# When the opening of a decoder-layer kernel asks for its inputs, and idle matmuls before its first norm

## The chip, the cores and the metric

The kernel runs on all eight cores of one Trainium2 chip (two dies of four cores). Every core runs the same program on its own share of the tokens: one prompt of 2048 tokens and 16 sample sequences of 8 tokens. The metric is the device time in microseconds (us) of the slowest core. Lower is better.

## What is computed

One decoder layer, for prompt and sample with the same weights; widths are 1024 (model) and 2816 (hidden). Cut to what matters here:

```python
def layer_forward(x, conv_buf, lru_h, pool_buf, mem_k, mem_v, pos0, p):
    x = x + 0.5 * swiglu(rmsnorm(x, p['ffn1_norm']), ...)      # f1
    h = rmsnorm(x, p['mix_norm'])
    ...                                                        # RG-LRU and pooling mixer, w_in and w_out
    x = x + cross_attend(rmsnorm(x, p['xattn_norm']), mem_k, mem_v, p['xattn_wq'], p['xattn_wo'])
    x = x + 0.5 * swiglu(rmsnorm(x, p['ffn2_norm']), ...)      # f2
mk, mv = mem_kv(mem_prompt, mem_norm, xattn_wk, xattn_wv)      # for the prompt: rmsnorm(mem) @ wk, @ wv
```

A final RMSNorm follows. The keys and values of the memory (256 tokens for each prompt) are outputs as well. Activations and sums are float32, the operands of matmuls bfloat16.

## The kernel before, in words

**Tiling.** A core holds its x transposed in on-chip memory (`xT`, 128 x 17408 float32): channels on partitions, tokens along the free dimension. There are four prompt blocks of 512 tokens, A0, A1, B0 and B1, and the sample block S of 128 tokens. A block has eight chunks of 128 channels. The prompt's x is 2 MB for each block and S's 0.5 MB.

**Weights** come in slabs of 128 x 2048, float32 in memory and cast to bfloat16 on the way, into eight buffers (`NSLAB`). GpSimd asks for them (`load`, L1014 to L1019), with a wait for the buffer's last reader and for the events in `after`. A gate/up slab of f1 or f2 holds one 128-column piece of both w_gate and w_up. One such slab on one block is 16 matmuls: eight gate (`gate`, L310) and eight up; I call this a unit. The 22 slabs of an FFN go in thirds of 8, 7 and 7, each followed by four slabs of w_down. The event `("gu", F, t, fl, b)` is the end of the unit of slab fl in third t on block b.

**The opening.** SyncE asks for A0's x in four pieces of 512 KB, with the gains and small vectors behind the first piece (`setup_s`, L1033 to L1039), then at once for A1 and S (`load_x`, L1041). The strand `inputs` (L1911) orders SyncE's work: memory (`mem_in`) after unit 3 of A0, B0 and B1 after units 5 and 7 of A1, and the sample's history last. The first f1 slab is asked for at the start; the second waits for the fourth piece of A0's x.

**The norm of a block** (`fresh`, L1887): ScalarE and VectorE square the eight chunks (`squares`; L533 and L763); TensorE multiplies the squares by a matrix of 1/1024 (`norm_sum`, eight matmuls `psb<-hM,onesm`); ScalarE makes rstd = exp(-0.5 ln(...)) in two instructions (L540 and L542); VectorE writes the products x * gain * rstd to `hF` (L773) in four parts of two chunks. The first gate of a block waits for these parts one by one (`group` with `nid`).

**The memory strand** (`memory`, L1506): squares on ScalarE (L548), their sum, rstd, the products, then eight groups of matmuls for the keys with wk (`mem_k`) and eight for the values with wv (`mem_v`), each of eight matmuls of 256 columns. Results are copied out and stored by SyncE. The slabs of wk and wv stand at the head of the second stream of loads (L1937 and L1938); that stream's first load waits for unit 5 of A0.

**The order of the work.** All engines' programs come from one walk over strands (`walk`). A planner (`Conductor`, L1227) runs it once against a table of costs. It picks for each engine the strand whose events, banks and slabs are there first, by rank among those at hand; transfers are served one by one in this table. The order it finds is written out for each engine, and each engine executes its list strictly in that order. `need(engine, keys...)` only steers the planner; waits on the chip are those that the operation itself emits. In `slab_stream` (L1371) the number `depth` says how many loads of a stream may be planned before the slab of an earlier one is spent.

## Time and profile before

| | us |
|---|---|
| median of 3 runs | 1426.83 (1426.32 to 1429.49) |
| profiled execution | 1427.61 |
| its span, slowest core (core 0) | 1426.1 |
| span of the fastest core (core 7) | 1408.3 |
| TensorE (PE) busy, core 0 | 1363.3 |
| VectorE (DVE) busy | 824.7 |
| ScalarE (ACT) busy | 501.4 |
| GpSimd (POOL) busy | 143.3 |

The profile is one execution, recorded on every core; times are from the span's start. A row of a timeline gives start, duration, engine, line of the kernel, operation, output<-inputs, sizes and how many instructions are merged; in brackets the idle time of the engine before it and what ended that. PE is a matmul, PEld its weight load. SPq and POOLq rows are DMA requests as issued.

### The profile page before, as it was taken

The numbers are of one execution on the slowest core, as the hardware profiler recorded it, in microseconds if no ns is written. First come the engines' busy times: TensorE is split into PE (matmuls) and PEld (weight loads), VectorE is DVE, ScalarE is ACT, GpSimd is POOL, SyncE is SP. The second block draws the span as 40 slices with busy tenths as digits, with TensorE's granted clock in tenths as the row PEclk, the third lists the DMA queues.
The fourth block names the chain that finished last, engine by engine and source line by source line (L and its number), as shares of the span: only waits on it lengthen the run. The fifth ranks groups of instructions, "written<-read, shape, count | busy, mean of one in ns | idle before, by whom it ended". The sixth has DMA issues, their size and how long they took to land.

```text
span 1426.1 us, 23944 instructions; the slowest of 8 cores (1408.3 to 1426.1 us)
## 1 busy us (share of the span) xinstructions
PE 1363.3 (96%) x7756; PEld 670.8 (47%) x7756; DVE 824.7 (58%) x1538; ACT 501.4 (35%) x939; POOL 143.3 (10%) x303
## 2 busy tenths in 40 slices
PE   3979999998999999999999999999999999999996
PEld 1445555544445444454444444444444455555553
DVE  3634454486855677556778557576564774444446
ACT  3411140125534256254438343174254241011123
POOL 1010100001010010101011110111111100000000
PEclk9999999999999999999999999999999999999998
DMA  9479734308555474656487895987989894333303
GB/s 213 94 155 218 134 54 76 66 14 144 94 103 90 74 119 82 104 91 112 85 141 129 129 171 100 162 135 117 158 143 178 146 214 78 64 67 65 66 12 133
DMA packets 44327, 161.61 MB, mean 113 GB/s; under 512 B 5296, under 2 KB 7344, under 8 KB 42672
## 3 DMA queue, kind: packets, MB, share of 16 engines
q0 software_dynamic: 38448, 137.77, 57.6%
q1 hardware_dynamic: 5760, 22.30, 4.7%
q8 instruction: 68, 1.11, 0.3%
q14 instruction: 51, 0.42, 0.1%
HBM read 286.14 MB, written 11.67 MB: 209 GB/s over the span
## 4 chain that ended last, share of the span: by engine, by line
PE 86%; DMA 10%; issue 1%; DVE 1%; ACT 1%; POOL 0%; SPq 0%; DVEq 0%; ACTq 0%; POOLq 0%
PE psb L307 82%; PE psb L426 3%; DMA slab<-win 2%; DMA slab<-wo 2%; DMA slab<-cv 1%; DMA slab<-wk 1%; DMA slab<-wq 1%; DMA slab<-wout 1%; DMA xT<-x 1%; DMA slab<-ck 1%; DVE hF L773 1%; PE psb L458 1%; DMA R<-mem 0%; DVE xT L773 0%; PE psb L492 0%
## 5 line engine op out<-in xcount | busy, mean ns | idle before, releaser
L307 PE MATMUL psb<-hF,slab 128*128 128x512 bf16 (+1 forms) x3520 | 666.8, 348 | 4.1 <-DVE hF L773 4.1
L307 PEld LDWEIGHTS psb<-hF,slab 128*128 128x128 bf16 x3520 | 313.9, 98 | 333.7 <-issue 13.1
L307 PE MATMUL psb<-a,slab 128*128 128x512 bf16 (+1 forms) x1760 | 330.8, 347 | 1.5 <-DVE a L748 1.5
L527 ACT ACTIVATE sgt<-psb 128x512 f32<-128x512 f32 (+1 forms) x220 | 116.8, 532 | 503.9 <-PE psb L307 492.1
L740 DVE SCALAR_TENSOR_TENSOR sgt<-sgt,psb 128x512 f32<-128x512 f32 (+1 forms) x220 | 133.0, 607 | 195.3 <-ACT sgt L527 194.9
L307 PEld LDWEIGHTS psb<-a,slab 128*128 128x128 bf16 x1760 | 157.0, 98 | 163.9 <-issue 2.8
L756 DVE SCALAR_TENSOR_TENSOR xT<-psb,xT 128x512 f32<-128x512 f32 (+1 forms) x240 | 143.1, 609 | 125.4 <-PE psb L307 124.5
L748 DVE TENSOR_TENSOR a<-sgt,psb 128x512 bf16<-128x512 f32 (+1 forms) x220 | 132.3, 607 | 68.0 <-PE psb L307 55.8
L307 PE MATMUL psb<-hM,slab 128*128 128x512 bf16 x640 | 143.7, 382 | 6.6 <-DMA slab<-win 3.5
L533 ACT ACTIVATE hM<-xT 128x512 bf16<-128x512 f32 (+1 forms) x118 | 67.4, 603 | 102.0 <-DVE xT L956 46.8
L307 PEld LDWEIGHTS psb<-hM,slab 128*128 128x128 bf16 x640 | 62.4, 98 | 83.7 <-issue 11.8
L307 PE MATMUL psb<-yM,slab 128*128 128x512 bf16 x256 | 57.2, 379 | 3.9 <-DMA slab<-wo 3.8
L426 PE MATMUL psb<-yM,slab 128*128 128x512 bf16 x256 | 56.9, 379 | 2.0 <-DMA slab<-wout 1.9
L773 DVE SCALAR_TENSOR_TENSOR hF<-xT,gains_s,rstd 128x512 bf16<-128x512 f32 (+1 forms) x80 | 48.8, 665 | 12.0 <-ACT rstd L542 9.0
L307 PE MATMUL psb<-hM,onesm 128*128 128x512 bf16 (+1 forms) x136 | 32.5, 384 | 19.1 <-ACT hM L533 19.0
L773 DVE SCALAR_TENSOR_TENSOR hM<-xT,gains_s,rstd 128x512 bf16<-128x512 f32 x64 | 44.7, 746 | 6.4 <-ACT rstd L542 6.3
L1019 POOL DMA_DIRECT2D slab<-f2gu x44 | 23.2, 528 | 236.4 <-PE psb L307 226.3
L1003 DVE TENSOR_TENSOR xT<-xT,psb 128x512 f32<-128x512 f32 (+1 forms) x40 | 24.1, 607 | 35.8 <-PE psb L307 35.7
L1019 POOL DMA_DIRECT2D slab<-f1gu x44 | 23.4, 535 | 207.6 <-PE psb L307 185.5
L956 DVE TENSOR_TENSOR xT<-xT,psb 128x512 f32<-128x512 f32 (+1 forms) x40 | 24.1, 607 | 33.7 <-PE psb L426 33.7
L307 PEld LDWEIGHTS psb<-yM,slab 128*128 128x128 bf16 x256 | 24.5, 98 | 35.5 <-issue 6.9
L964 DVE TENSOR_REDUCE nmx<-psb 128x2 f32<-128x512 f32 x40 | 25.6, 684 | 26.8 <-PE psb L307 25.4
(159 smaller groups left out, 957.2 us busy)
## 6 DMA issues: line engine op xcount, KB each, us to landing
slab<-f1gu POOLq DMA_DIRECT2D x44, 512.0 KB, 6.1
slab<-f2gu POOLq DMA_DIRECT2D x44, 512.0 KB, 6.9
slab<-win POOLq DMA_DIRECT2D x30, 512.0 KB, 6.7
slab<-wout POOLq DMA_DIRECT2D x20, 512.0 KB, 6.4
slab<-wq POOLq DMA_DIRECT2D x20, 512.0 KB, 6.4
slab<-wo POOLq DMA_DIRECT2D x20, 512.0 KB, 7.1
slab<-ck POOLq DMA_DIRECT2D x16, 512.0 KB, 8.9
slab<-cv POOLq DMA_DIRECT2D x16, 512.0 KB, 8.3
```

Of the source, the lines that this page charges most:

```text
L307: ins = self.pe.matmul(out, l, r, start=(i == 0), stop=(i == len(pairs) - 1))
L426: ins = self.pe.matmul(ps[:, 0:W], v[:, k, (d % 2) * 128:(d % 2) * 128 + 128], y[:, k, 0:W], start=(i == 0), stop=(i == 7))
L527: e.activation(C.sgt[i][:, 0:W], C.psb[slot[0]][:, 0:W], AF.Tanh, scale=0.5).then_inc(*self.up("tanh", "t", F, t, fl, b))
L533: e.activation(sq[:, c, 0:W], C.X[b][:, c, :], AF.Square).then_inc(*self.up("sqa", "sq", nid, c))
L740: e.scalar_tensor_tensor(s, s, 1.0, C.psb[slot[0]][:, 0:W], ALU.add, ALU.mult).then_inc(*self.taken(slot, "s", F, t, fl, b))
L748: e.tensor_tensor(C.a[:, fl, f0:f0 + W], C.sgt[i][:, 0:W], C.psb[slot[0]][:, 0:W], ALU.mult).then_inc(*self.taken(slot, "a", F, t, fl, b))
L756: e.scalar_tensor_tensor(x, C.psb[slot[0]][:, 0:W], 0.25, x, ALU.mult, ALU.add).then_inc(*self.taken(slot, "x", F, t, b, d))
L773: ins = e.scalar_tensor_tensor(x if dst is None else dst(c), x, C.gains[:, gi, c:c + 1], rs, ALU.mult, ALU.mult)
L956: e.tensor_tensor(x, x, C.psb[slot[0]][:, 0:W], ALU.add).then_inc(*self.taken(slot, "x", "mx", b, d))
L964: ins = e.reduce_max(C.nmx[k][:, 2 * i:2 * i + 2], C.psb[slots[i][0]][:, :].rearrange("p (a m) -> p a m", a=2), axis=AX.X, negate=True)
L1003: e.tensor_tensor(x, x, C.psb[slot[0]][:, 0:W], ALU.add).then_inc(*self.taken(slot, "x", "xa", b, d))
L1019: self.pool.dma_start(out=self.C.slabs[i][:, 0:n], in_=src[:, 0:n]).then_inc(*self.dma("w%d" % i, "slab", key))
```

## The change

Four edits. The `inputs` strand asks for A1 when f1's second slab has landed, for S when A1 has landed, for memory after unit 2 of A1, for B0 when the last slab of wv has landed and for B1 when B0 has. The gains and vectors stand behind the second piece of A0 instead of the first. The third f1 slab waits for A1's x; six f1 slabs may be planned without a spent slab (`early`); the stream with wk at its head waits for the memory's landing instead of unit 5 of A0. A tile `idle` of 512 bfloat16 columns is zeroed at the start; a strand `opening` puts 30 matmuls on it at the head of TensorE's list, and 14 more follow the sum of squares of A0.

```diff
--- before.py
+++ after.py
@@ -140,6 +140,7 @@
     C.Pn = [rb(4096 + 512 * i, 1024) for i in range(2)] + [rs(1024, 1024)]
     C.PT = [rb(5120 + 512 * i, 1024) for i in range(2)] + [rs(1536, 1024)]
     C.Ob = rs(0, 1024)
+    C.idle = rs(1536, 1024)[:, 0:512]
     C.sU = r(0, 1472).rearrange("p (c s t) -> p c s t", c=4, s=16)
     C.sP = [r(1472 * (1 + i), 1472).rearrange("p (c s t) -> p c s t", c=4, s=16) for i in range(2)]
     C.sL = r(4416, 704).rearrange("p (c s t) -> p c s t", c=4, s=16)
@@ -197,6 +198,7 @@
     def full(self, slot):
         return self.S["full%d" % slot[0]], slot[1] + 1
 
+    def warm(self, n, first): pass
     def gate(self, F, t, fl, b, key, slot, nid): pass
     def up_proj(self, F, t, fl, b, key, slot): pass
     def down(self, F, t, nf, d, b, key, slot): pass
@@ -307,6 +309,14 @@
             ins = self.pe.matmul(out, l, r, start=(i == 0), stop=(i == len(pairs) - 1))
         return ins
 
+    def warm(self, n, first):
+
+        C = self.C
+        if first:
+            self.pe.wait_ge(*self.ev("idle"))
+        for i in range(n):
+            self.pe.matmul(C.psb[7][:, :], C.onesm[:], C.idle, start=True, stop=True)
+
     def gate(self, F, t, fl, b, key, slot, nid):
         C, W, f0 = self.C, WIDTH[b], FCOL[b]
         w = self.slab(key)
@@ -705,6 +715,7 @@
         e.memset(C.epsc[:], EPS)
         e.memset(C.onec[:], 1.0)
         e.memset(C.onesm[:], 1.0 / 1024.0)
+        e.memset(C.idle, 0.0).then_inc(*self.up("prep", "idle"))
         e.memset(C.pstate[:], 0.0).then_inc(*self.up("prep", "prep"))
 
     def lam(self):
@@ -1032,11 +1043,11 @@
 class SyncProgram(Program):
     def setup_s(self):
         C, e = self.C, self.sp
-        e.dma_start(out=C.xT[:, 0:1024], in_=C.x_d[:, 0:1024]).then_inc(*self.dma("xp0", "xp", 0))
-        e.dma_start(out=C.gains[:].rearrange("p a c -> p (a c)"), in_=C.gains_d).then_inc(*self.dma("const", "const0"))
-        e.dma_start(out=C.vec[:], in_=C.vec_d).then_inc(*self.dma("const", "const"))
-        for i in range(1, 4):
+        for i in range(4):
             e.dma_start(out=C.xT[:, 1024 * i:1024 * i + 1024], in_=C.x_d[:, 1024 * i:1024 * i + 1024]).then_inc(*self.dma("xp%d" % i, "xp", i))
+            if i == 1:
+                e.dma_start(out=C.gains[:].rearrange("p a c -> p (a c)"), in_=C.gains_d).then_inc(*self.dma("const", "const0"))
+                e.dma_start(out=C.vec[:], in_=C.vec_d).then_inc(*self.dma("const", "const"))
 
     def load_x(self, b, after):
         C, e = self.C, self.sp
@@ -1368,9 +1379,9 @@
     RCOL = {"A0": (0, 512), "A1": (512, 1024), "B0": (0, 512), "B1": (512, 1024), "S": (1024, 1152)}
     sgt, CB, TI, soft = Buffer([], []), Buffer([], []), Buffer([], []), Buffer([], [])
 
-    def slab_stream(loads, depth, after):
+    def slab_stream(loads, depth, after, early=0):
         for i, (key, src, n) in enumerate(loads):
-            keys = [] if i < depth else [("spent", loads[i - depth][0])]
+            keys = [] if i < max(depth, early) else [("spent", loads[i - depth][0])]
             g = yield need(POOL, *keys, *after.get(i, ()), slab=True)
             T.slabs[key] = g.slab
             E.load(g.slab, key, src, n, after.get(i, ()))
@@ -1400,6 +1411,10 @@
     def down_evict(F, t, d, b, slot):
         yield need(DVE, ("dn", F, t, b, d))
         E.down_x(F, t, d, b, slot)
+
+    def opening():
+        yield need(PE, ("idle",))
+        E.warm(30, True)
 
     def ffn_block(F, b, bi, blocks):
         fid = F[0]
@@ -1474,6 +1489,8 @@
         g = yield need(PE, *squared, banks=(kind, 1))
         slot = g.slots[0]
         E.norm_sum(nid, b, sq, slot, squared)
+        if nid == "F1A0":
+            E.warm(14, False)
         g = yield need(ACT, ("sum", nid), hold=[rs[b]])
         lo, hi = RCOL[b]
         E.norm_rstd(nid, C.rstd[:, lo:hi], hi - lo, slot, g.fr)
@@ -1911,15 +1928,13 @@
     def inputs():
         yield need(SP)
         E.setup_s()
-        yield need(SP)
-        E.load_x("A1", ())
-        yield need(SP)
-        E.load_x("S", ())
-        after = [("gu", ("f1", "A"), 0, 3, "A0")]
+        for b, after in (("A1", [("slab", (("f1", "A"), "gu", 1))]), ("S", [("xin", "A1")])):
+            yield need(SP, *after)
+            E.load_x(b, after)
+        after = [("gu", ("f1", "A"), 0, 2, "A1")]
         yield need(SP, *after)
         E.mem_in(after)
-        for b, fl in (("B0", 5), ("B1", 7)):
-            after = [("gu", ("f1", "A"), 0, fl, "A1")]
+        for b, after in (("B0", [("slab", ("wv", 3))]), ("B1", [("xin", "B0")])):
             yield need(SP, *after)
             E.load_x(b, after)
         yield need(SP)
@@ -1933,14 +1948,15 @@
     E.setup_p()
     K.begin(inputs(), (0,))
     K.begin(consts(), (0,))
-    K.begin(slab_stream(ffn_loads(), 4, {1: [("xp", 3)]}), (1,))
+    K.begin(slab_stream(ffn_loads(), 4, {1: [("xp", 3)], 2: [("xin", "A1")]}, 6), (1,))
     first_side = [(("wk", j), C.W["wk"][j], SLAB) for j in range(4)] + [(("wv", j), C.W["wv"][j], SLAB) for j in range(4)]
-    K.begin(slab_stream(first_side + side_loads(["A0", "A1", "B0", "B1"]), 3, {0: [("gu", ("f1", "A"), 0, 5, "A0")]}), (2,))
+    K.begin(slab_stream(first_side + side_loads(["A0", "A1", "B0", "B1"]), 3, {0: [("memin",)]}), (2,))
     K.begin(slab_stream(sample_loads(), 2, {0: [("dn", ("f1", "A"), 2, "S", 0)]}), (0,))
     K.begin(fresh("A0", [[("xp", c // 2)] for c in range(8)], C.hM8, hM), (0,))
     K.begin(fresh("A1", [[("xin", "A1")]] * 8, C.yM8, yM), (0,))
     K.begin(fresh("S", [[("xin", "S")]] * 8, C.hS, None), (0,))
     K.begin(memory(), (2,))
+    K.begin(opening(), (0,))
     K.begin(later(fresh("B0", [[("xin", "B0")]] * 8, C.hM8, hM), ("gu", ("f1", "A"), 1, 5, "A0"), eng=DVE), (1,))
     K.begin(later(fresh("B1", [[("xin", "B1")]] * 8, C.yM8, yM), ("gu", ("f1", "A"), 1, 6, "A0"), eng=DVE), (1,))
     for F in ORDER:
```

## Rows read from the trace of the kernel before

**Rows 1.** Page, busy time, share of the span and instructions of each engine.

```profile
PE 1363.3 (96%) x7756; PEld 670.8 (47%) x7756; DVE 824.7 (58%) x1538; ACT 501.4 (35%) x939; POOL 143.3 (10%) x303
```

**Rows 2.** View by cores: span and mean granted TensorE clock.

```profile
core 0: 1426.1 us, clock 0.994
...
core 7: 1408.3 us, clock 0.993
```

**Rows 3.** Timeline of core 0, opening.

```profile
14.66 1.15 ACT L533 ACTIVATE hM<-xT 128x512 bf16<-128x512 f32 x2 [0.89 <-DMA xT<-x]
...
16.26 1.15 ACT L533 ACTIVATE hM<-xT 128x512 bf16<-128x512 f32 x2 [0.45 <-DMA xT<-x]
...
17.66 3.57 PE L307 MATMUL psb<-hM,onesm 128*128 128x512 bf16 x8 [17.66 <-ACT hM L533]
...
22.84 5.39 DVE L773 SCALAR_TENSOR_TENSOR hF<-xT,gains_s,rstd 128x512 bf16<-128x512 f32 x8 [4.89 <-ACT rstd L542]
...
24.40 1.01 PE L307 MATMUL psb<-hF,slab 128*128 128x512 bf16 x2 [3.17 <-DVE hF L773]
...
28.38 4.28 PE L307 MATMUL psb<-hF,slab 128*128 128x512 bf16 x10 [0.31 <-DVE hF L773]
...
32.49 1.89 PE L307 MATMUL psb<-yM,onesm 128*128 128x512 bf16 x8
...
34.22 0.61 PE L307 MATMUL psb<-hS,onesm 128*128 128x128 bf16 x8
```

**Rows 4.** Waits of TensorE to 130 us, cores 0 and 7: us, times, longest.

```profile
PE psb L307 <- DMA slab<-wk: 8.7, 2, 6.2
...
PE psb L307 <- DMA slab<-wk: 5.3, 3, 2.4
```

**Rows 5.** Timeline of core 0, TensorE alone.

```profile
55.14 1.03 PE L307 MATMUL psb<-R,onesm 128*128 128x256 bf16 x8 [1.71 <-ACT R L548]
...
95.01 3.57 PE L307 MATMUL psb<-R,slab 128*128 128x256 bf16 x16 [6.16 <-DMA slab<-wk]
98.38 3.01 PE L307 MATMUL psb<-hF,slab 128*128 128x512 bf16 x8
101.23 1.91 PE L307 MATMUL psb<-R,slab 128*128 128x256 bf16 x16
...
153.33 46.07 PE L307 MATMUL psb<-hF,slab 128*128 128x512 bf16 x272
```

**Rows 6.** Core 0: 52 to 77 us (clock, DMA share, GB/s last), requests, landings.

```profile
52.00:77.00 25.00, 23.29 (x160) 12.85 (x159) 13.26 (x30) 10.75 (x23) 0.00 (x0) 1.00 0.12 22
...
77.54 1.59 POOL L1019 DMA_DIRECT2D slab<-wk  x3 [26.94 <-PE psb L307]
...
80.10 0.33 SPq L1046 DMA_DIRECT2D xT<-x  x1
...
slab<-f1d POOLq DMA_DIRECT2D x1, 512.0 KB, 6.1
...
R<-mem SPq DMA_DIRECT2D x1, 1024.0 KB, 7.0
...
slab<-wk POOLq DMA_DIRECT2D x4, 512.0 KB, 18.5
...
xT<-x SPq DMA_DIRECT2D x1, 2048.0 KB, 16.1
```

**Rows 7.** Sync queue on core 0, to 13.2 and to 16.2 us: packets, MB, share.

```profile
q1 hardware_dynamic: 761, 1.91, 50.8%
...
q1 hardware_dynamic: 913, 2.94, 60.6%
```

**Rows 8.** Timeline of core 7, TensorE alone.

```profile
91.81 3.48 PE L307 MATMUL psb<-R,slab 128*128 128x256 bf16 x16 [2.39 <-DMA slab<-wk]
```

**Rows 9.** Timeline of core 0, SyncE and VectorE: B1 asked for, B0 first read.

```profile
112.74 0.34 SPq L1046 DMA_DIRECT2D xT<-x  x1
...
196.66 1.89 DVE L763 TENSOR_TENSOR hM<-xT 128x512 bf16<-128x512 f32 x3
```

## Prediction, made before the changed kernel was run

> **What bounds the kernel now.** I read the shares of the page first: TensorE is busy for 96% of the slowest core's span [rows 1], so a microsecond comes off the end only where TensorE stands still or runs at its lower clock. The cores' view comes next: core 0 is the slowest and core 7 the fastest, 17.8 us apart [rows 2], with one program, so their differences show which stalls depend on chance. The time is core 0's, and I make the sum for it. Third, the timeline of the opening on core 0 [rows 3]. TensorE does nothing until 17.66, because the last two squares of A0's x can be taken only from 16.26, when the last of four pieces of x has landed. Then eight matmuls for the sum of squares take 3.57 us, where the same shape takes 1.89 us at 32.49: these are the two clocks, 1.2 and 2.4 GHz. From the sum's end (21.23) to 24.40 TensorE waits 3.17 us for rstd and the first two hF tiles. The eight gate matmuls follow DVE's eight products (5.39 us), still at the low clock, and the eight up matmuls too: the first unit of work (one slab on one block, 16 matmuls) ends at 32.49. At the high clock eight matmuls run from one start to the next in 1.73 us (32.49 to 34.22), so a unit is 3.46 us.
>
> Fourth, what TensorE waits for later. Core 0 waits 8.7 us for slabs of wk, core 7 5.3 us [rows 4]. The starts show what comes with it [rows 5]: after 6.16 us of standing still, 16 matmuls of 256 columns take 3.57 us instead of 1.91, and eight of 512 take 3.01 instead of 1.89. That is 1.66 + 1.12 = 2.8 us of clock. A smaller stall, 1.71 us at 55.14, is ScalarE's: its squares of the memory stand in its queue, wait for that transfer, and hold the tanh evictions behind them. From 101.23 on no row of TensorE shows a wait, up to and past the long run of 272 matmuls that starts at 153.33. So what is saved before it moves everything behind it forward.
>
> Fifth, why wk is late. The DMA engines move next to nothing from 52 to 77 (share 0.12) [rows 6], because GpSimd stands at a wait for gate/up number 5 of A0 until 77.54 and only then asks for three wk slabs, another load and, 2.56 us later, SyncE asks for 2 MB of B0's x. A slab that is nearly alone lands in 6.1 us; these wk slabs take 18.5, beside x that takes 16.1 [rows 6].
>
> **The change, part by part (core 0).**
>
> *A0's x.* A1 and S now leave the queue behind A0's last piece; the constants move behind the second piece, at no cost, as only products at 22.84 need them. By 16.2 us the sync queue had moved 2.94 MB, of which A0 and the constants are 2.14: 0.80 MB of A1 went by first. In the last 3.0 us it moved 2.94 - 1.91 = 1.03 MB [rows 7], that is 343 GB/s, so the gain is at most 0.80 MB / 343 GB/s = 2.3 us. It is at least nothing: the last two pieces came 1.60 us apart (14.66 to 16.26), and 0.52 MB in 1.6 us is 328 GB/s, nearly the whole rate, so on the DMA engine that finished last no A1 packet was in between. I take 0.5 us, near the nothing. The Trainium skill ("DMA: Bandwidth & Descriptors", Queues, rings and completion order) says that on each DMA engine descriptors are consumed in ring order; by that rule alone A1, asked for later, cannot delay A0, and this term would be 0.
>
> *Idle matmuls.* One memset on DVE ahead of its wait for x costs nothing. Thirty matmuls from about 1.7 us: if all ran at 0.43 us they would end at 14.5, ahead of the sum at 17.2, so they can't be late. Do they help the sum? They end between 8 us (30 x 0.216 = 6.5) and 14.5, so 3 to 9 us of standing still follow. A stand of 6.16 us took the clock down on core 0 [rows 5], one of 2.39 us did on core 7 [rows 8]. I take 0 for the sum, with 3.57 - 1.89 = 1.7 us as the other end. The skill ("TensorE: Matmul & The Clock Gate", Part 1) calls the throttled state the default, to which a long enough idle stretch returns the array; by that the sum stays slow.
>
> The fourteen behind the sum fill the 3.17 us wait: 3.0 us at the high clock, 6.0 at the low one. Now TensorE runs without a break from 17.2. Its first burst at the low clock, from 24.40, had turned fast by 32.49, so the clock should be up by about 25, and the fourteen end near 26. The gate catches up with DVE: its last pair can start at 28.38 as before, and with 10 matmuls of 0.216 behind it the unit ends at 30.54, not 32.49: **-1.95 us**. If zeros do not raise the clock, gate starts at 26.9 and 16 x 0.427 end at 33.7: +1.2. Ends: -1.95 and +1.2; I take the first, since nothing in a row ties the clock to values.
>
> *A1 in turn.* Slab 1 is asked for after A0's last piece as before, now alone: 6.1 us, so about 22.8. SyncE waits for it and asks for A1. Its 2 MB: memory's 1 MB took 7.0 us [rows 6], and 1 MB more at 343 GB/s is 3.1 us, with a part of the 7.0 due to slabs ahead; I take 8.5, so 31.3. GpSimd's slab 2 waits for that, with slabs 3 to 5 and the constants behind it, and S on SyncE: slab 2 at 31.3 + 6.1 + about 1 for S = 38.4. TensorE has A0 on slabs 0 and 1 (30.5 + 3.5 = 34.0 less the 0.5 of above, 33.5) and A1's sum (1.9), then waits: 38.4 - 35.4 = 3.0. A1's squares (eight of 0.6 to 0.7 on two engines) start at 31.3 and are in time. I take **+2.8**, ends 0 and +9.3 (A1 as slow as B0, 16.1 us). The two short stands may bring the clock down: **+0.8**, ends 0 and 1.7.
>
> *Memory.* Asked for behind unit 2 of A1, its transfer shows the same wait on ScalarE, but farther from the loads: **-0.9**, ends -1.7 and 0. When: 38.4 and five units (A0 on 2 and 3, A1 on 0, 1 and 2) give 55.7, and 7.0 us of transfer 62.7. Its sum, products and evictions are as many as before, only earlier. Slabs 6 and 7 go out around wk in GpSimd's queue; slab 7 may stand behind the wait for memory until 63, and is first used by unit 7 of A0, near 90 (a slab is two units of 3.46 us and 0.9 of S, 16 times 0.055 from 34.22 to 34.66: 7.8 us; seven of them from about 34).
>
> *wk and wv.* They are asked for when memory has landed, near 63, while the queue is empty, and B0's x only after wv 3. Each wk slab then lands in about 6 us; the norm of memory takes as long. The 8.7 us and the 2.8 us of clock go: **-11.5**, ends -11.5 and 0. What hid B0 and B1 still does: they are first read at 196.66 [rows 9]. Behind B0's wait on SyncE stand the stores of k and v, whose staging DVE must reuse; the plan places them, and DVE has slack.
>
> **Sum:** -0.5 - 1.95 + 2.8 + 0.8 - 0.9 - 11.5 = **-11.2 us**. The profiled execution took 1427.6 us around its span of 1426.1; that gives 1416.4. The median of the runs is 0.8 lower, so **1415.6**. Core 7, with 5.3 us of wk instead of 8.7, gains less and ends nearer to core 0.
>
> **Rivals.** *The collision moves (ends slower).* B0 and B1 now go back to back behind wv 3, some 32 us of shared engines (2 x 16.1), while slabs for the first down projections and the second third of f1 are due, 7.8 us of work apart. If the plan, which serves transfers one by one, again counts on slabs earlier than they come, the first costs what B0 costs now (11.5) and the second what core 7 waits (5.3): -11.2 + 16.8 = +5.6, 1432.4. It decides once such waits pass 11.2 us. For it: wk was just that. Against: B1 was sent at 112.74 among such loads [rows 9], and TensorE did not wait from 101.23 on. *A1's turn is long.* It lands like B0, in 16.1 us: TensorE waits 9.3, not 2.8: 1422.1. For it: B0's x took that; against: no load runs beside it here. *All of it.* A0's x gains 2.3, the sum runs fast (1.7), no wait for slab 2, memory's stall goes: -2.3 - 1.7 - 1.95 - 1.7 - 11.5 = -19.2, 1407.6. For it: 0.80 MB did go ahead. *Zeros wake nothing,* so the change doesn't do what its words say: -11.2 + 3.15 = -8.0, 1418.8.
>
> **How the numbers follow.** Forecast 0.54, within about 1412 to 1420; all of it 0.14; long turn 0.13; zeros 0.05; collision 0.14, of which some 0.03 stays faster or the same. A measurement of this kernel tells about 0.2% (2.9 us) from no change. Faster by more: 0.54 + 0.14 + 0.05 + most of 0.13 = 0.83; slower 0.11; the same 0.06. The range takes in the all-of-it and long-turn cases and leaves out the collision: 1406 to 1425. Behind the opening the written order of the whole kernel is planned anew, and small waits for slabs (1 to 3 us each) may come or go; that widens both ends by 2 us.
>
> **What would show it.** In the changed profile: the last piece of A0's x at 15.5 to 16; the sum still near 3.57 us; the first unit's end near 30; a wait for slab 2 near 36, some 3 us; DMA busy from 63 to 77; no wait for wk over 1 us, and no 256-column group of 16 over 1.95 us; the long run of 272 near 142 instead of 153. It is wrong if a new wait for f1d, f1gu or win appears while x is moving, or if wk still waits.

## The result, and the profile after

The change makes the kernel faster by less than a fifth of one per cent: the ratio to the kernel before is 0.9982, with a 95% interval from 0.9974 to 0.9990. The medians, taken side by side, are 1426.23 us after and 1429.58 us before (22 runs each). The prediction was 11.2 us faster, a ratio of 0.992. The profiled execution took 1427.68 us; its slowest core is core 5, and I read that core. In some executions a whole die ran at a lower clock; they are in no ratio given here.

The view by cores of the kernel after (span, mean granted clock), where before stands in [rows 2]:

```profile
core 0: 1421.1 us, clock 0.988
core 1: 1401.3 us, clock 0.995
...
core 4: 1405.7 us, clock 0.992
core 5: 1426.2 us, clock 0.990
```

Four cores end between 1401.3 and 1406.5 and four between 1421.0 and 1426.2, one of each kind in every pair (0 and 1, 2 and 3, and so on). The kernel before had such pairs too, 10.4 to 15.0 us apart in its profiled execution; here they are 16.6 to 20.5 apart. The gap is taken up in the last section. Next, the opening, to be held against [rows 3]. The timeline of the kernel after, core 5, all engines:

```profile
2.07 8.12 PE L318 MATMUL psb<-RS,onesm 128*128 128x512 bf16 x30 [2.07 <-DVE pstate_s L719]
...
15.51 1.15 ACT L543 ACTIVATE hM<-xT 128x512 bf16<-128x512 f32 x2 [0.61 <-DMA xT<-x]
...
16.92 3.57 PE L309 MATMUL psb<-hM,onesm 128*128 128x512 bf16 x8 [6.73 <-ACT hM L543]
...
20.29 4.12 PE L318 MATMUL psb<-RS,onesm 128*128 128x512 bf16 x14
...
27.64 5.77 PE L309 MATMUL psb<-hF,slab 128*128 128x512 bf16 x26 [0.73 <-DVE hF L784]
...
34.27 1.89 PE L309 MATMUL psb<-yM,onesm 128*128 128x512 bf16 x8 [0.87 <-ACT yM L543]
...
37.38 0.61 PE L309 MATMUL psb<-hS,onesm 128*128 128x128 bf16 x8 [1.22 <-ACT hS L543]
...
39.49 32.91 PE L309 MATMUL psb<-hF,slab 128*128 128x512 bf16 x192 [1.50 <-DMA slab<-f1gu]
```

The 30 idle matmuls take 8.12 us. That is less than 30 x 0.427 = 12.8 and more than 30 x 0.216 = 6.5: some eight ran at the low clock and the others at the high one, so zeros do raise it. TensorE then stands still for 6.73 us, and the sum runs at the low clock again, 3.57 us as before. The 14 behind the sum take 4.12 us, so they began low and ended high. The last two gate matmuls start at 27.64, and with 8 up matmuls behind them the first unit ends at 27.64 + 10 x 0.216 = 29.8, against 32.49 before. That holds for five of the eight cores. On cores 2, 4 and 7 the same 26 matmuls take 7.46 us instead of 5.77: eight more of them ran at the low clock, and 1.7 us of the gain is missing there. Then come the three new stands of A1's turn: 0.87, 1.22 and 1.50 us, 3.6 in all.

The same core later, TensorE alone, where before stands in [rows 5]:

```profile
89.33 1.91 PE L309 MATMUL psb<-R,slab 128*128 128x256 bf16 x16 [0.28 <-DMA slab<-wk]
...
111.94 1.89 PE L309 MATMUL psb<-a,slab 128*128 128x512 bf16 x8
119.78 31.99 PE L309 MATMUL psb<-a,slab 128*128 128x512 bf16 x184 [5.95 <-DVE R L804]
```

The wait for wk is down to 0.28 us, from 6.16 and 2.5, and its group of 16 runs at the high clock. But there is a wait that the kernel before did not have: 5.95 us for VectorE's line 804. That line copies the value results (`mem_vst`) into a staging tile for SyncE to store. So the next view is VectorE's own, on the same core:

```profile
119.20 0.42 DVE L804 COPY R<-psb 128x256 f32<-128x256 f32 x1 [11.68 <-DMA pmv<-R]
119.55 0.68 DVE L759 TENSOR_TENSOR a<-sgt,psb 128x512 bf16<-128x512 f32 x1
...
123.03 0.42 DVE L804 COPY R<-psb 128x256 f32<-128x256 f32 x1 [2.80 <-DMA pmv<-R]
```

VectorE stood still for 11.68 us, in the middle of its list, until a store of the values had landed. There are four staging tiles, and the fifth copy waits for the first store. The copy reads a bank of matmul results and frees it, and TensorE waits for that bank: the copy ends at 119.62 and TensorE goes on at 119.78, while the product behind the copy (`a<-sgt,psb`) ends only at 120.23. SyncE's requests on core 5 show why the store is late:

```profile
81.40 11.23 SPq L1068 DMA_DIRECT2D pmk<-R  x8
96.64 4.67 SPq L1074 DMA_DIRECT2D pmv<-R  x4
106.13 0.34 SPq L1057 DMA_DIRECT2D xT<-x  x1
119.70 8.80 SPq L1074 DMA_DIRECT2D pmv<-R  x4
```

Eight stores of keys (128 KB each, 1 MB) are asked for from 81.40 to 92.6, then four of values from 96.64. The fifth copy starts at 119.20, when the first of them has landed: it took some 22.5 us. What shared the DMA engines with them, in the DMA view of core 5, 96 to 120 us (queue: packets, MB, share of the 16 engines; then requests, how many, KB each, median us to landing):

```profile
q0 software_dynamic: 988, 3.59, 90.6%
q1 hardware_dynamic: 988, 0.90, 13.9%
...
xT<-x SPq DMA_DIRECT2D x1, 2048.0 KB, 27.1
...
pmv<-R SPq DMA_DIRECT2D x5, 128.0 KB, 25.4
```

GpSimd's queue (q0, the weight slabs) and SyncE's (q1, the stores) moved exactly as many packets, 988, but 3.59 MB against 0.90: some 3.6 KB a packet against 0.9. A row of these stores is 256 float32, 1 KB. One for one is what the Trainium skill says under "DMA: Bandwidth & Descriptors" (Queues, rings and completion order): an engine takes turns between the queues that have work for it, packet by packet. The trace agrees in the count. So 1 MB of keys in small packets ahead of the first value store moves at about 0.9 MB in 24 us while slabs are loading.

Last, the clock behind the new wait. The view by stretches of core 5, TensorE alone (stretch, length, PE busy with its matmuls, granted clock, DMA share, GB/s):

```profile
119.78:123.00 3.22, 3.22 (x8) 0.50 1.01 180
123.00:126.00 3.00, 3.00 (x11) 0.74 1.07 221
126.00:130.00 4.00, 4.00 (x32) 1.00 1.02 367
```

The granted clock is 0.50, then 0.74, then 1.00: eight matmuls took 3.22 us instead of 1.73, and 11 took 3.00 instead of 2.4. The same 192 matmuls that take 39.66 us here (111.94 to 151.60) take 31.20 in an experiment below that has no such wait. The difference, 8.5 us, is 5.95 of standing still and 2.5 of clock.

**The ledger,** core 5 after against core 0 before, up to the long run that started at 153.33 [rows 5] and now starts at 151.60:

| | forecast us | measured us |
|---|---|---|
| A0's x (sum starts at 16.92, was 17.66) | -0.5 | -0.7 |
| first unit | -1.95 | -1.95 |
| stands of A1, S, slab 2 | +2.8 | +3.6 |
| clock behind them | +0.8 | +1.7 |
| memory's stall | -0.9 | -1.7 |
| wk waits | -8.7 | -8.4 |
| clock behind wk | -2.8 | -2.8 |
| staging tiles of the values | 0 | +6.0 |
| clock behind that | 0 | +2.5 |
| sum | -11.2 | -1.75 |

The start of the long run itself moved by -1.73; the ratio of the runs is worth -2.6 us at the end. The ledger sets one core beside another, and cores differ: the sum of squares starts between 16.80 and 17.66 us on the cores of before and between 15.67 and 17.09 after. The medians of the eight, 17.27 and 16.41, give -0.9 for the first term. The +1.7 of clock comes from eight matmuls at 0.427 us behind 39.49. On this core everything that was in the forecast came, within a microsecond each; what was costed at nothing is worth 8.5 us.

### The profile page after: what moved, and what is told of

Its sections match the earlier page's. It is cut to its first block, busy times and chain, and to the rows that moved or that the text cites. A ratio compares the mean times of both kernels' runs of the same rounds, so it can differ in the third digit from the quotient of the medians.

```text
span 1426.2 us, 24038 instructions; the slowest of 8 cores (1401.3 to 1426.2 us)
## 1 busy us (share of the span) xinstructions
PE 1373.9 (96%) x7800; PEld 675.0 (47%) x7800; DVE 826.8 (58%) x1540; ACT 500.5 (35%) x938; POOL 143.2 (10%) x303
## 4 chain that ended last, share of the span: by engine, by line
PE 84%; DMA 12%; issue 2%; DVE 1%; ACT 0%; POOL 0%; SPq 0%; DVEq 0%; ACTq 0%; POOLq 0%
PE psb L309 80%; PE psb L436 3%; DMA slab<-win 2%; DMA pmv<-R 2%; DMA xT<-x 1%; DMA slab<-cv 1%; DMA slab<-wout 1%; DMA slab<-wo 1%; DMA slab<-wk 1%; DMA slab<-f1gu 1%; DMA slab<-wq 1%; PE psb L468 1%; DVE xT L784 0%; PE psb L488 0%; PE psb L502 0%
## 5 line engine op out<-in xcount | busy, mean ns | idle before, releaser
L309 PEld LDWEIGHTS psb<-hF,slab 128*128 128x128 bf16 x3520 | 313.8, 98 | 330.3 <-issue 10.9
L975 DVE TENSOR_REDUCE nmx<-psb 128x2 f32<-128x512 f32 x40 | 25.7, 683 | 26.8 <-PE psb L309 25.4
L857 DVE SCALAR_TENSOR_TENSOR R<-R,vec_s 128x512 f32<-128x512 f32 x48 | 35.9, 750 | 8.4 <-ACT R L592 5.0
```

Of the source, the lines that this page charges most:

```text
L309: ins = self.pe.matmul(out, l, r, start=(i == 0), stop=(i == len(pairs) - 1))
L857: ins = e.scalar_tensor_tensor(cv, u[:, k:k + 512], C.convw[:, c, k:k + 1], cv, ALU.mult, ALU.add)
L975: ins = e.reduce_max(C.nmx[k][:, 2 * i:2 * i + 2], C.psb[slots[i][0]][:, :].rearrange("p (a m) -> p a m", a=2), axis=AX.X, negate=True)
```

## The experiments

The theory after this reading: the wk gain is real and is spent in the ring of four staging tiles. The rivals: B0's x, asked for between the stores, is what holds them back; the idle matmuls or the turn of the requests cost more than the trace shows; or two cores of a pair slow each other by their weight traffic. Twelve kernels were run. "Slowest" is the slowest core of the profiled execution.

### Eight staging tiles (e1_v8)

Kernel after, with four more tiles on the columns where memory's x lay, so that no copy waits for a store.

```diff
-    C.vst = [r(6144 + 256 * i, 256) for i in range(4)]
+    C.vst = [r(6144 + 256 * i, 256) for i in range(4)] + [r(256 * i, 256) for i in range(4)]
...
-        if i >= 4:
-            e.wait_ge(*self.ev("vout", i - 4))
-        e.tensor_copy(C.vst[i % 4], C.psb[slot[0]][:, 0:256])
+        e.tensor_copy(C.vst[i], C.psb[slot[0]][:, 0:256])
```

> The changed kernel with eight staging tiles for v instead of four, so VectorE never waits for a v store. Theory 1 (the gain went into the staging ring: VectorE stands 11.7 us and TensorE 5.9 us for the landing of v store 0): both waits are gone, the long run of 272 starts 6 to 8 us sooner on the slower cores (near 144 to 146 instead of 151.6), time about 1419, ratio to before 0.992 to 0.995. Theory 2 (the gain went mostly into the opening, where A1's turn makes TensorE wait for x and for slab 2): less than 3 us better than the changed kernel, ratio 0.996 to 0.998. Theory 3 (whatever is saved early is taken back by later slab waits): the long run starts sooner, but the end does not.

Measured: 1419.33 us (4 runs), ratio 0.9933 (0.9906 to 0.9959) to before. Waits of TensorE on core 7, which ends at 1417.6 (the slowest, core 0, at 1418.3), to 150 us (us, times, longest):

```profile
PE psb L309 <- DMA slab<-f1gu: 1.9, 1, 1.9
PE psb L309 <- ACT hS L543: 1.8, 1, 1.8
PE psb L309 <- DMA slab<-wk: 0.2, 1, 0.2
```

and its timeline, TensorE alone:

```profile
113.33 31.36 PE L309 MATMUL psb<-a,slab 128*128 128x512 bf16 x192
144.53 15.65 PE L309 MATMUL psb<-hF,slab 128*128 128x512 bf16 x94
```

No wait for line 804 is left; the run that was broken at 111.94 goes through, and the long run starts at 144.53 instead of 151.60, 7.1 us sooner (on core 0, the slowest, it starts at 142.94). The end is 7 us sooner as well, by the ratios. The staging wait is shown to be the cost, and taking it away leaves close to what was forecast.

### B0's x asked for only when the last value store has landed (e2_b0_late)

```diff
-        for b, after in (("B0", [("slab", ("wv", 3))]), ("B1", [("xin", "B0")])):
+        for b, after in (("B0", [("vout", 7)]), ("B1", [("xin", "B0")])):
```

> The changed kernel with B0's x asked for only when the last v store has landed. If B0's 2 MB in SyncE's queue is what makes the v stores late, VectorE's wait for store 0 falls from 11.7 us to under 4 and the time by about 5 us. If the stores are late by themselves (1 MB of k stores ahead of them in the queue, in rows of 1 KB, beside slab loads), the wait stays at 10 to 13 us, since B0 stands behind stores 0 to 3 in the queue, and the time stays within 3 us of the changed kernel.

Measured: 1426.33 us (10 runs), 0.9993 (0.9979 to 1.0008). VectorE on core 2, the slowest:

```profile
123.05 0.42 DVE L804 COPY R<-psb 128x256 f32<-128x256 f32 x1 [13.41 <-DMA pmv<-R]
```

VectorE waits 13.41 us and TensorE 7.7 with no x in the queue at all. B0 is not what holds the stores back.

### The memory part alone (e3_mem_alone)

Kernel before, with only these: memory after unit 2 of A1, the wk stream after memory, B0 and B1 after wv 3 and B0.

```diff
-        after = [("gu", ("f1", "A"), 0, 3, "A0")]
+        after = [("gu", ("f1", "A"), 0, 2, "A1")]
...
-        for b, fl in (("B0", 5), ("B1", 7)):
-            after = [("gu", ("f1", "A"), 0, fl, "A1")]
+        for b, after in (("B0", [("slab", ("wv", 3))]), ("B1", [("xin", "B0")])):
...
-{0: [("gu", ("f1", "A"), 0, 5, "A0")]}
+{0: [("memin",)]}
```

> The kernel before with the memory part of the change alone (memory after unit 2 of A1, wk and wv after memory's landing, B0 after wv 3, B1 after B0). Theory 1: the waits for wk (5 to 9 us) go and a wait on the v stores of 2 to 7 us comes; ratio to before 0.996 to 0.999. If the memory strand alone were the whole gain that was forecast: 11 us, ratio 0.992.

Measured: 1425.09 us (11 runs), 0.9980 (0.9969 to 0.9991), the whole gain of the change. VectorE on core 6, the slowest:

```profile
114.86 0.42 DVE L793 COPY R<-psb 128x256 f32<-128x256 f32 x1 [13.61 <-DMA pmv<-R]
```

TensorE waits 7.1 us for it and not at all for wk. The new wait comes from this part and needs neither of the others.

### The kernel after without its 44 idle matmuls (e5_no_idle)

```diff
-        if nid == "F1A0":
-            E.warm(14, False)
...
-    K.begin(opening(), (0,))
```

> The changed kernel without its 44 idle matmuls. The first unit ends about 2 us later on the slower cores, as it did before. If that carries through, the time is 2 us above the changed kernel, ratio 0.999 to 1.001; if the slack up to slab 2 and A1's x swallows it (TensorE waits there anyway), the time is the same as the changed kernel's within 1 us, and the waits at A1's sum and slab 2 shrink by the 2 us.

Measured: 1426.95 us (12 runs), 0.9986 (0.9973 to 0.9998), where the kernel after has 0.9982. On the slowest core, core 4, TensorE waits 7.6 us for line 804, 1.6 for S's squares and 2.2 for slab 2. Its sum starts at 16.87 as on core 5 of the kernel after, its first unit ends later, and the opening's stands do not shrink to make room (3.8 us for 3.6); its long run starts at 153.66, 2.1 us later than 151.60. At the end the idle matmuls can't be seen, but the intervals of the two ratios are too wide to tell a loss of 2 us from none.

### The turn of the requests alone (e4_turn_alone)

Kernel before, with A1, S and the third slab in turn and six slabs planned ahead; memory, wk, B0 and B1 as before, no idle matmuls.

```diff
-        yield need(SP)
-        E.load_x("A1", ())
-        yield need(SP)
-        E.load_x("S", ())
+        for b, after in (("A1", [("slab", (("f1", "A"), "gu", 1))]), ("S", [("xin", "A1")])):
+            yield need(SP, *after)
+            E.load_x(b, after)
...
-4, {1: [("xp", 3)]})
+4, {1: [("xp", 3)], 2: [("xin", "A1")]}, 6)
```

> The kernel before with only the turn of the requests in the opening: A1 after the second f1 slab has landed, S after A1, the third slab after A1's x; memory, wk, B0 and B1 as before, no idle matmuls. If the turn costs what the changed kernel shows (waits of some 4 us at A1's and S's sums and slab 2, and a lower clock after them, against 0.4 us from an earlier A0), the time is 3 to 6 us above before, ratio 1.002 to 1.004. If the forecast's small price holds (2.8 + 0.8 - 0.5): 1.002. If A1's x no longer beside A0's is worth more than the waits: below 1.000.

Measured: 1436.07 us (5 runs) against 1426.74, 1.0064 (1.0041 to 1.0088): 9 us slower. The waits of TensorE to 150 us on core 5, the slowest:

```profile
PE psb L307 <- DMA slab<-wk: 6.5, 2, 4.0
PE psb L307 <- ACT R L548: 4.4, 1, 4.4
...
PE psb L307 <- DMA slab<-f1gu: 2.0, 1, 2.0
PE psb L307 <- ACT hS L533: 1.5, 1, 1.5
PE psb L307 <- ACT yM L533: 0.5, 1, 0.5
```

The waits of the turn itself (yM, hS, f1gu) are 4.0 us here, and memory's stall has grown from 1.7 [rows 5] to 4.4, since memory is still tied to unit 3 of A0 and, as I read it, now meets the delayed slabs. The loss is there in the opening: the long run starts at 160.89, against 153.56 on core 5 of before. The turn is a loss by itself. In the kernel after memory is asked for later, and there is no stall for it.

### The idle matmuls alone (e6_idle_alone)

Kernel before, with the tile, the memset, and the 30 and 14 matmuls, and nothing else.

```diff
+        if nid == "F1A0":
+            E.warm(14, False)
...
+    K.begin(opening(), (0,))
```

> The kernel before with the 44 idle matmuls alone. The first unit ends 2 us sooner on cores that ran it at the lower clock, and no wait for x follows that could swallow it: 1 to 2.5 us below before on the slower cores, ratio 0.998 to 0.9995. If it makes no difference even here, some later wait (memory's squares, wk) takes it: 1.000.

Measured: 1428.74 us (11 runs) against 1426.74, 1.0013 (1.0003 to 1.0024). What the 44 matmuls do to the first unit depends on the core. On core 2, the slowest, the unit ends at 31.44, 14.56 us behind the start of its sum; core 2 of before has 14.62. Its last ten matmuls took 4.00 us, most of them at the low clock, and nothing was gained. On core 0 the unit ends 12.87 us behind the start of the sum, against 14.83 before, and that is not waited away in the opening: TensorE waits 8.1 us for wk (8.7 before), and the long run starts at 151.05 against 153.33. Yet the runs show no gain at the end, and by the interval a loss of 0.03 to 0.24%. I have no row for where the 2 us go behind the long run; the profiled execution, 1423.59 us, was the fastest of the eleven.

### The kernel after without the turn (e7_no_turn, e8_no_turn_v8)

A1 and S asked for at once, the third slab not waiting; e7 keeps four tiles, e8 has eight.

```diff
-        for b, after in (("A1", [("slab", (("f1", "A"), "gu", 1))]), ("S", [("xin", "A1")])):
+        for b, after in (("A1", ()), ("S", ())):
...
-4, {1: [("xp", 3)], 2: [("xin", "A1")]}, 6)
+4, {1: [("xp", 3)]})
```

> The changed kernel with A1 and S asked for at once and the third slab not waiting for A1; four staging tiles as in the changed kernel. The turn costs the slower cores about 6 us up to the long run of 272 when the staging wait is away (136 to 144 against 136 to 139). Here the staging ring is left: if it is a bound of its own (stores of k and v that end at a time of their own), the 6 us turn into a longer wait of VectorE (over 14 us) and the time stays at 1424 to 1426. If the two add up, the time is 1419 to 1421 and the ratio 0.994 to 0.996.

> The changed kernel with A1 and S asked for at once, as before, the third slab not waiting for A1, and eight staging tiles for v. Theory 1 with a costly turn: neither the staging wait (6 us) nor the waits for A1, S and slab 2 (4 us) are left: time about 1414 to 1417, ratio 0.989 to 0.992, better than eight tiles alone (0.9933). If the turn costs nothing to the end: 0.993.

Measured: e7 1427.81 us (11 runs) against 1432.21, 0.9974 (0.9958 to 0.9991); e8 1417.29 us (4 runs) against 1426.74, 0.9944 (0.9925 to 0.9963). In e7, VectorE on core 7, the slowest:

```profile
115.29 0.42 DVE L804 COPY R<-psb 128x256 f32<-128x256 f32 x1 [13.70 <-DMA pmv<-R]
```

VectorE came to this wait at 115.29 - 13.70 = 101.59 us, 5.9 us sooner than in the kernel after (107.52), and was let go 3.9 us sooner: 2 us of the saved turn went straight into the staging wait, and TensorE's part of that wait grew from 5.95 to 7.2 us. In e8 the slowest core, core 0, has this from 29 us on, TensorE alone:

```profile
30.16 1.89 PE L309 MATMUL psb<-yM,onesm 128*128 128x512 bf16 x8
31.89 0.61 PE L309 MATMUL psb<-hS,onesm 128*128 128x128 bf16 x8
32.33 27.85 PE L309 MATMUL psb<-hF,slab 128*128 128x512 bf16 x175
```

No stand at all, where the kernel after has three. The long run starts between 136.3 and 138.9 on all cores. In e1 it starts between 142.1 and 144.5 on the four cores that trail in their pairs, and between 136.1 and 138.1 on the four that lead: up to there the turn costs the trailing cores some 6 us and the leading ones nothing. Yet e8 ends at 1417.29 and e1 at 1419.33, and their ratios (0.9944 and 0.9933, each to its own runs of before) do not tell them apart. Core 0 is the slowest in both profiles: there e8 leads by 5.6 us at the long run (137.33 against 142.94) and by 2.3 at the end (1416.0 against 1418.3), so 3.3 us are lost in between. Waits of TensorE on e8's core 0 from 310 to 690 us:

```profile
PE psb L309 <- DMA slab<-win: 5.3, 3, 3.1
...
PE psb L309 <- DMA slab<-f1gu: 1.4, 1, 1.4
```

Core 0 of e1, over the same work (315.6 to 695.6 us), waits 3.1 us for win and not at all for f1gu. From 137 us to the end all waits for slabs come to 18.7 us in e8 and 16.1 in e1. So 2.6 of the 3.3 us went into waits for slabs: a TensorE that comes sooner waits for slabs that do not.

### The kernel after without the stores of the keys (e9_no_kstore)

The eight stores of keys are left out, with the waits for them, so the keys of the memory do not reach the output; the matmuls and copies stay.

```diff
-        yield need(SP, ("kst", c))
-        E.k_out(c)
```

> The changed kernel leaves out the eight stores of k (1 MB; the output for the prompt's keys is not written); four staging tiles for v, as in the changed kernel. If the v stores are late because the k stores stand ahead of them in SyncE's queue, v store 0 lands within 8 us of its request and VectorE waits less than 1 us for it; time near 1419. If each v store is slow by itself (rows of 1 KB beside slab loads), it still takes over 15 us and VectorE waits 5 us or more.

Measured: 1420.76 us (8 runs) against 1426.74, 0.9951 (0.9935 to 0.9966). VectorE on core 4, the slowest:

```profile
106.71 0.42 DVE L804 COPY R<-psb 128x256 f32<-128x256 f32 x1
109.75 0.43 DVE L804 COPY R<-psb 128x256 f32<-128x256 f32 x1 [0.28 <-DMA pmv<-R]
112.90 0.42 DVE L804 COPY R<-psb 128x256 f32<-128x256 f32 x1 [2.72 <-DMA pmv<-R]
```

and the DMA view of the same core, 96 to 110 us:

```profile
pmv<-R SPq DMA_DIRECT2D x5, 128.0 KB, 11.9
```

The first row is the fifth copy: with the four tiles kept, its wait falls from 11.68 us to none. The sixth waits 0.28 us and the seventh 2.72. The first five stores land in 11.9 us (median) instead of 25.4, which is between the two expectations, and TensorE does not wait for line 804. What delays the first value stores most is the 1 MB of keys ahead of them in SyncE's queue.

### The memory part with eight tiles (e10_mem_v8)

e3 with e1's tiles: no idle matmuls, no turn.

```diff
-    C.vst = [r(6144 + 256 * i, 256) for i in range(4)]
+    C.vst = [r(6144 + 256 * i, 256) for i in range(4)] + [r(256 * i, 256) for i in range(4)]
```

> The kernel before with the memory part and eight staging tiles, and neither idle matmuls nor the turn. If idle matmuls bring nothing to the end (with them alone the ratio was 1.0013), this is the same as the kernel with them (0.9944) within 0.001; if the 2 us of the first unit do reach the end here, 0.9955 to 0.996.

Measured: 1421.88 us (5 runs) against 1432.21, 0.9928 (0.9901 to 0.9955). The idle matmuls and the turn add nothing to this that the runs could show: e1, e8 and e10 overlap. All three beat both kernels.

### Half of every slab's traffic (e11_half_slabs)

Kernel after; the second half of each weight slab is not loaded but left at zero, so about half of every product with the weights is missing. It also adds eight memsets of VectorE at the start, so the 30 idle matmuls begin at 10.68 instead of 2.07 (core 4).

```diff
-        self.pool.dma_start(out=self.C.slabs[i][:, 0:n], in_=src[:, 0:n])
+        h = SLAB // 2
+        self.pool.dma_start(out=self.C.slabs[i][:, 0:h], in_=src[:, 0:h])
...
+        for s in C.slabs:
+            e.memset(s[:, 1024:2048], 0.0)
```

> The changed kernel leaves out the second half of each weight slab's transfer (columns 1024 to 2047 are zeros in every slab buffer, so all results that use them are wrong; half the weight traffic, and zeroed weights). If the 13 to 25 us between the cores 0 and 1, 2 and 3, 4 and 5, 6 and 7 come from the memory bandwidth that such two cores share, the gap inside each pair falls under 5 us and waits for slabs fall under 3 us in total. If the gap comes from elsewhere (the clock, the start), it stays over 12 us. VectorE's wait for the v stores falls too, if slab traffic is what slows the stores: under 4 us instead of 11.7.

Measured: 1423.73 us (4 runs) against 1432.21, 0.9945 (0.9916 to 0.9973). On core 4 the first four value stores land in 17.8 us (median) and all eight in 13.8; in the kernel after it is 25.7 and 18.5 on core 5. So the slabs are part of what slows the stores, as two queues sharing the engines would have it, but a smaller part than the keys: without these the first four take 11.6 (e9). VectorE still waits 10.9 us for the first of them on core 4 and 4.8 on core 5, and TensorE 2.9 and nothing. I had expected less than 4. The written order is another one here (all eight groups of keys stand in a row, and TensorE waits 5.3 us for wv on core 4), so these can't be set beside the kernel after line by line.

The gaps within the pairs were 15.4, 2.1, 16.9 and 13.4 us in the profiled execution. In the other two that count in the ratio they were 7.5, 4.4, 6.1, 5.1 and 4.2, 10.6, 4.5, 5.0. The median of the twelve is 5.6 us, where the kernel after has 18.8 (80 gaps, none under 8.7). So with half of the weight traffic most of the gap closed, though not in every execution.

One thing more: here the idle matmuls end just ahead of the sum (19.2 on core 4), and the sum takes 1.89 us, the high clock, where it takes 3.57 behind a stand of 6.73 us in the kernel after. It also starts later, at 19.23.

### The turn for x only (e12_turn_x_only)

Kernel after with eight tiles; A1 and S in turn, but the third slab not waiting for A1.

```diff
-4, {1: [("xp", 3)], 2: [("xin", "A1")]}, 6)
+4, {1: [("xp", 3)]}, 6)
```

> The changed kernel with eight staging tiles, A1 still asked for after slab 1 and S after A1, but slab 2 no longer waiting for A1's x. If the chain slab 1, A1, slab 2 is what the turn costs, the wait for slab 2 (1.5 to 2 us) and the lower clock behind it go, A1's x comes later than 31.6, beside slabs, and the waits for A1's and S's sums grow; in sum better than eight tiles alone by 1 to 2 us (1417 to 1418). If slabs beside A1 slow it as B0's did wk, A1 comes after 38 and the time is 1420 or more.

Measured: 1429.77 us (11 runs) against 1432.21, 0.9989 (0.9974 to 1.0004), some 8 us behind e1 by the ratios. SyncE and TensorE on core 1, the slowest:

```profile
21.86 16.46 SPq L1055 DMA_DIRECT2D xT<-x  x2
...
74.83 0.33 SPq L1061 DMA_DIRECT2D R<-mem  x1
```

```profile
50.57 1.01 PE L309 MATMUL psb<-hS,onesm 128*128 128x128 bf16 x8 [3.58 <-ACT hS L543]
...
57.26 1.01 PE L309 MATMUL psb<-hF,slab 128*128 128x512 bf16 x2 [2.27 <-DVE hF L784]
```

The first row's length reaches from the request for A1 to the one for S, and so holds A1's own transfer: 16.46 us beside the slabs, against 9.99 in e1 (core 7), where the slabs wait. Everything of A1 and S comes later, memory among it (74.83 instead of 63.49). So the third slab's wait earns its place as long as A1 is asked for this late; e8, which asks for A1 at once, has no stand in the opening at all.

## Why the prediction was right and wrong

**The bound, and what wk cost: right.** The stall for wk was 8.7 us and is 0.3, and the clock behind it (2.8) is back. The times on the way were off, and had room: memory was asked for at 62.05 and not at 55.7, wk at 67.56 and not near 63, and a slab of wk took 11.1 us (median of four) and not about 6. No group of 16 waited over 0.28 us for one on core 5.

**A0's x and the idle matmuls: right in size up to the first unit, on this core.** -0.7 for -0.5, and -1.95 for -1.95. The gain of A0's x goes with asking for A1 later: with A1 asked for at once (e7 and e8) the median start over the cores is 17.21 and 16.94, against 16.41 in the kernel after and 16.37 in e1. So the term is not the 0 that the prediction works out from ring order. The exact -1.95 is partly luck: three of eight cores missed 1.7 us of it. The sum stayed at 3.57 us behind 6.73 us of standing still, as taken, and zeros did raise the clock. The last link, "what is saved before it moves everything behind it forward", does not always hold. In e1 the 7 us up to the long run are 7 at the end. Of e8's 5.6 us on core 0, 2.3 arrive, and waits for slabs take most of the rest; e6's 2.3 us on core 0 do not show in its ratio.

**A1's turn: the mechanism right, the size low.** 2.8 us was forecast for the stands and 3.6 came, 0.8 for the clock and 1.7 came: 5.3 in all, near the 6 us by which e8 leads e1 at the long run. It is a price of the trailing cores alone; cores 1, 3, 4 and 7 of the kernel after have none of these stands.

**The step that failed** is: "Behind B0's wait on SyncE stand the stores of k and v, whose staging DVE must reuse; the plan places them, and DVE has slack." It saw the right place and costed it at nothing, for two wrong reasons. First, it looked for the danger in B0's wait, and B0 had no part in it (e2). Second, slack is a share of time, and a wait within a strictly ordered list does not draw on it: VectorE is busy for 58% and still held TensorE for 5.95 us, as the copy it waited at is what frees the bank that TensorE needs next. The rows of before that would have told it are these, VectorE on core 0:

```profile
144.26 0.41 DVE L793 COPY R<-psb 128x256 f32<-128x256 f32 x1
...
147.48 0.43 DVE L793 COPY R<-psb 128x256 f32<-128x256 f32 x1 [1.01 <-DMA pmv<-R]
```

The first is the fifth copy. SyncE had asked for the first value store at 120.69, so 23.6 us lay between, about what a store takes; the next copies already wait. In the kernel after the first store goes at 96.64 and VectorE stands at the fifth copy from 107.52, 10.9 us later. The order that was planned around a late wk had spread keys and values wide enough for four tiles; the new one has not, and e3 shows that moving memory is enough for that. The price, 6.0 + 2.5 = 8.5 us up to the long run, is shown by e1 (7.0 us at the end, from 0.9982 to 0.9933); e9 shows that the keys in the queue make most of it. With the price gone the long run starts at 142.94 on core 0, near the forecast 142.

**The rivals.** "The collision moves" was right in kind: the sum was eaten by a new wait that arises from loads in one stretch. But I had put it at slabs for the down projections and at B0 with B1 back to back, and there nothing waited; what collided was stores with slabs. "A1's turn is long" did not come: A1 took 8.1 to 10 us, not 16.1. It would have, had the slab not waited for it (e12: 16.46 us). The 9.3 us that this rival gave TensorE to wait do not come out of its own terms: 2.8 + 16.1 - 8.5 is 10.4. Nothing hangs on it here.

**The slowest core.** I made the sum for core 0 and took the spread of cores for chance; the last section shows that it has a form. Cores that lead their pair gained more, core 1 from 1411.1 to 1401.3: they have no stand of A1's turn, wait 2.2 to 3.4 us for line 804 where the others wait 5.9 to 6.7, and start the long run at 138.8 to 143.1, the others at 151.6 to 152.7. The metric is of those that trail.

**Left open:** where e6 loses behind the long run what it had gained before it, and why it is, by its interval, a little slower than before; and what decides which core of a pair leads.

## What to carry to other kernels

Before you take a stall away, list what was paced by it: every ring of buffers whose reuse waits for a store, and how many bytes of the same queue, at which size of row, stand ahead of that store. An engine that runs its list in order has no slack at a wait; ask what the waiting instruction and those behind it would set free, and not how busy the engine is. And when savings at the start do not arrive at the end, look for transfers whose time does not depend on the engine that was made faster.

## What the runs showed of the hardware

**Small packets beside large ones.** Stores of 128 KB in rows of 1 KB, the first four of the values, took 25.7 us to land (median, core 5) behind 1 MB of such stores and beside the slab queue, 17.8 with half of the slab traffic (core 4) and 11.6 without the 1 MB ahead (core 4). From 96 to 120 us the two queues moved 988 packets each.

**One of each pair of cores trails.** In all 20 executions of the kernel after that count in the ratio, and in all four pairs (0 and 1, 2 and 3, 4 and 5, 6 and 7), one core ended 8.7 to 25.3 us ahead of the other, with a median of 18.8; the one ahead ended between 1398 and 1411. Which of the two it was changed from run to run. One run gave 1402.6, 1420.6, 1406.4, 1423.3, 1421.7, 1403.7, 1419.7 and 1404.3. The kernel before has the same split, only narrower: 7.9 to 20.8 us, with a median of 13.2, in the 21 executions taken beside e1. The split is there in the opening: SyncE's rows for A1 and S on core 0, which trails, and then on core 1, which leads, of the same execution:

```profile
22.12 9.71 SPq L1057 DMA_DIRECT2D xT<-x  x2
```

```profile
20.10 8.10 SPq L1057 DMA_DIRECT2D xT<-x  x2
```

By 20.10 the leader's slab 1 had landed, 2 us ahead, and its A1 took 8.1 us for 2 MB against 9.7. The Trainium skill ("HBM Reference", Specifications (TRN2)) says that the two cores of a domain share its bandwidth, which fits with a pair in which one is served first. The trace agrees in part: in e11, with half the weight traffic, the median gap is 5.6 us. But e11 changed more than the traffic (half of each weight is zero, the written order is another one, VectorE has more to do at the start), and three of its twelve gaps stayed at 13.4 us or more. So the traffic is likely a large part of the cause, and that is not settled.
